# A decoder layer on 8 cores: block B0 summed beside kv, C's convolution as a step behind a block's taps, later W_ada sums from block 8

## The diff under test

Three things. (1) Block B0's weights are loaded and split beside kv's (behind kv's four units, ahead of the W_ada units of h), in a place of their own: kv's splits are packed in the first part of the ring. Its 24 matmuls are made three at a time, with each part k of kv, into another bank (M2); its convolution stands behind ql's product, and kd (dt, rotary key, normed latent) behind that. The fill pieces start at block 1 in place of 0, and the links come one block later. (2) C's convolution (8 VectorE instructions) leaves the step that folds `cw` and is a step `c_conv` of its own, two blocks' ends later, behind that block's SiLU in the list. (3) ADA_FROM is 8 in place of 5: the 32 later sums with W_ada begin at block 8.

```diff
+KV_LEN = KV_ROWS * KVD
+EARLY_SPLITS = KV_UNITS + 1
-ADA_FROM = 5
+ADA_FROM = 8
...
-    order += [("mm", "ql", 0, 0, 2), ("ev", "ql", 0), ("kd",)]
+    order += [("mm", "ql", 0, 0, 2), ("ev", "ql", 0)]
...
-    links = [[("fold", "ql", 0)], [("qrms",)], [("qrep",), ("lat_t",)], [("uq",), ("dt_own",)],
-             [("qn_t",), ("dt_sum",), ("qr_t",)], [("uk",), ("kr_t",), ("seg",)]]
+    links = [[], [("fold", "ql", 0)], [("qrms",), ("dt_own",)], [("qrep",), ("lat_t",)], [("uq",), ("dt_sum",)],
+             [("qn_t",), ("qr_t",)], [("uk",), ("kr_t",), ("seg",)]]
...
             if step[1] == "cw":
-                later[1].append(("ct",))
+                later[1].insert(0, ("ct",))
+                behind[1].append(("c_conv",))
...
-        if fill and filled * Y_FILL < (at + 1) * pieces_in:
+        if at and fill and filled * Y_FILL < (at + 1) * pieces_in:
             filled += 1
             fill_in()
         order.append(("silu", kind, f))
+        if at == 0:
+            order.append(("kd",))
+        order += behind.pop(0)
+        behind.append([])
...
-        _units = [("kv", 0, _h, False) for _h in range(KV_UNITS)]
+        _units = [("kv", 0, _h, False) for _h in range(KV_UNITS)] + [("B", 0, 0, False)]
...
+def split_before(s):
+    if s >= EARLY_SPLITS + RING:
+        return s - RING
+    if s >= EARLY_SPLITS:
+        return [SPLIT_AT["kv", 0, _p] for _p in range(1, KV_UNITS)][s - EARLY_SPLITS] \
+            if s < EARLY_SPLITS + KV_UNITS - 1 else SPLIT_AT["B", 0, 0]
+    return None
+
+def split_at(s):
+    if STREAM[SPLITS[s]][0] == "kv":
+        return STREAM[SPLITS[s]][2] * KV_LEN
+    return (RING - 1 if s < EARLY_SPLITS else (s - EARLY_SPLITS) % RING) * UNIT
...
+    def pre_bank(n):
+        return (W[(n - 1) % 2], w_free[(n - 1) % 2], (n - 1) // 2 + 2) if n else (M2, S["b0_free"], 1)
...
             # TensorE, step kv, for each k
+                    b0 = SPLIT_AT["B", 0, 0]
+                    if k == 0:
+                        lo_ready(pe, b0)
                     pe.wait_ge(S["h_lo"], k + 1)
                     for tb in range(TB):
                         for n, (hx, wx) in enumerate(((hhi, whi), (hhi, wlo), (hlo, whi))):
...
-            elif kind == "pre":
+                    for m, (wx, hx) in enumerate(((whi, hhi), (whi, hlo), (wlo, hhi))):
+                        ins = pe.matmul(M2[:, :], half_of(wx, b0, k * P, P), hx[:, k, :], start=k == 0 and m == 0,
+                                        stop=k == KC - 1 and m == 2)
+                    if k == KC - 1:
+                        ins.then_inc(S["w_done"], 1)
+            elif kind == "pre" and step != ("pre", "B", 0):
...
+                if name == "cw" and u0 == 0:
+                    pe.wait_ge(S["b0_free"], 1)
...
             # ScalarE, step kv
-                for tb in range(TB):
+                for tb in (2, 3, 0, 1):
...
             # VectorE, step kv_in
-                for s in range(KV_UNITS):
+                for s in range(EARLY_SPLITS):
                     lo_of(dve, s, S["w_lo"])
...
             # VectorE: the eight instructions of C's convolution, from "fold" of cw
+            elif kind == "c_conv":
+                for part in range(2):
+                    taken(dve, ("fold", "cw", 0), part)
+                ...
```

More of the change, by code:

```diff
@@ L153, in steps @@
     later = [[] for _ in range(8)]
+    behind = [[], []]
     def fill_in():
@@ L228 @@
         _units = [(_s[0], 0, _h, True) for _h in range(2)]
-    elif _s[0] == "pre":
+    elif _s[0] == "pre" and _s != ("pre", "B", 0):
         _units = [(_s[1], _s[2], 0, False)]
@@ L243, in split_of @@
     if step[0] == "kv":
-        return SPLIT_AT["kv", 0, KV_UNITS - 1]
-    if step[0] == "pre":
+        return EARLY_SPLITS - 1
+    if step[0] == "pre" and step != ("pre", "B", 0):
         return SPLIT_AT[step[1], step[2], 0]
     return None
+def split_before(s):
[9 more added lines that the diff above has]
+    return (RING - 1 if s < EARLY_SPLITS else (s - EARLY_SPLITS) % RING) * UNIT
 def of_later_ada(u):
@@ L272 @@
     _last = _last if _n is None else _n
-    _to = min(_last + RING - (KV_UNITS - 1 if _s[0] == "kv" else 1), len(SPLITS) - 1)
+    _to = min(_last + RING - (2 if _s[0] == "kv" else 1), len(SPLITS) - 1)
     while _to >= 0 and any(STREAM[_u][3] and UNIT_STEP[_u] + LAND_STEPS > _i and STREAM[_u][0] != "ada"
@@ L283 @@
     elif _i < ORDER.index(("kv",)):
-        _to = KV_UNITS - 1
+        _to = EARLY_SPLITS - 1
     SPLIT_BY.append(max(_to, SPLIT_BY[-1] if SPLIT_BY else -1))
@@ L503, in program @@
                  "q_sq", "q_inv", "q_n", "qr_v", "s_neg", "s_exp", "p_norm", "cv_acc", "cv_out",
-                 "cv_tap", "kv_used", "kv_done", "turn_done", "turn_free", "b_own_v", "xdt_v", "xd_v",
+                 "cv_tap", "b0_free", "kv_used", "kv_done", "turn_done", "turn_free", "b_own_v", "xdt_v", "xd_v",
                  "st_done", "st_v", "cb_m",
@@ L547, in unit_len, with half_of @@
         return UNIT_USED.get(STREAM[SPLITS[s]][0], UNIT)
+    def half_of(w, s, c0, n):
+        at = split_at(s) + c0
+        return w[:, :, :].rearrange("p r n -> p (r n)")[:, at:at + n]
     def hi_of(act, s):
         landed(act, SPLITS[s])
-        if s >= RING:
-            used(act, SPLITS[s - RING])
+        if split_before(s) is not None:
+            used(act, SPLITS[split_before(s)])
         n = unit_len(s)
-        act.activation(whi[:, s % RING, 0:n], raw[:, SPLITS[s] % RAW, 0:n], ACT.Copy).then_inc(S["w_hi"], 1)
+        act.activation(half_of(whi, s, 0, n), raw[:, SPLITS[s] % RAW, 0:n], ACT.Copy).then_inc(S["w_hi"], 1)
     def lo_of(eng, s, done):
@@ L558, in lo_of @@
         n = unit_len(s)
-        eng.tensor_tensor(wlo[:, s % RING, 0:n], raw[:, SPLITS[s] % RAW, 0:n],
-                          whi[:, s % RING, 0:n].bitcast(F32), ALU.subtract).then_inc(done, 1)
+        eng.tensor_tensor(half_of(wlo, s, 0, n), raw[:, SPLITS[s] % RAW, 0:n],
+                          half_of(whi, s, 0, n).bitcast(F32), ALU.subtract).then_inc(done, 1)
     def free_a(pe, step, n=0):
@@ L582, in gemm_bank_free @@
         if (name, n) in TAIL_GEMMS:
-            pe.wait_ge(w_free[TAIL_GEMMS.index((name, n)) % 2], len(PRE_ORDER) // 2 + 1)
+            b = TAIL_GEMMS.index((name, n)) % 2
+            pe.wait_ge(w_free[b], (len(PRE_ORDER) - b) // 2 + 1)
         before = [i for i in range(j) if gemm_bank(*GEMM_ORDER[i]) is gemm_bank(name, n)]
@@ L736, in _ @@
                         lo_ready(pe, s)
+                    b0 = SPLIT_AT["B", 0, 0]
+                    if k == 0:
+                        lo_ready(pe, b0)
                     pe.wait_ge(S["h_lo"], k + 1)
-                    at_k = slice(k % KV_ROWS * KVD, (k % KV_ROWS + 1) * KVD)
                     for tb in range(TB):
                         for n, (hx, wx) in enumerate(((hhi, whi), (hhi, wlo), (hlo, whi))):
-                            ins = pe.matmul(outs[tb][:, 0:KVD], hx[:, k, tb * P:(tb + 1) * P], wx[:, s % RING, at_k],
+                            ins = pe.matmul(outs[tb][:, 0:KVD], hx[:, k, tb * P:(tb + 1) * P],
+                                            half_of(wx, s, k % KV_ROWS * KVD, KVD),
                                             start=k == 0 and n == 0, stop=k == KC - 1 and n == 2)
@@ L750, in _ @@
                 lo_ready(pe, s)
-                pe.wait_ge(w_free[n % 2], n // 2 + 1)
-                out = W[n % 2]
+                out, freed, count = pre_bank(n)
+                pe.wait_ge(freed, count - 1)
                 for k in range(KC):
-                    cols = slice(k * P, (k + 1) * P)
                     for m, (wx, hx) in enumerate(((whi, hhi), (whi, hlo), (wlo, hhi))):
-                        ins = pe.matmul(out[:, :], wx[:, s % RING, cols], hx[:, k, :], start=k == 0 and m == 0,
+                        ins = pe.matmul(out[:, :], half_of(wx, s, k * P, P), hx[:, k, :], start=k == 0 and m == 0,
                                         stop=k == KC - 1 and m == 2)
@@ L1044, in _ @@
                 last = vcol("conv_w", (TAPS - 1) * CONV_BLOCKS + f)
-                act.activation(cv[:, n % CV, :], W[n % 2][:, :], ACT.Identity, scale=last,
+                act.activation(cv[:, n % CV, :], pre_bank(n)[0][:, :], ACT.Identity, scale=last,
                                bias=vcol("conv_b", f)).then_inc(S["cv_acc"], 1)
@@ L1050, in _ @@
                 splits(at)
-                act.wait_ge(w_free[n % 2], n // 2 + 2)
+                _, freed, count = pre_bank(n)
+                act.wait_ge(freed, count)
                 act.activation(cv[:, n % CV, :], cv[:, n % CV, :], ACT.Silu).then_inc(S["cv_out"], 1)
@@ L1277, in _ @@
                 dve.wait_ge(S["cv_acc"], n + 1)
-                place, src = cv[:, n % CV, :], W[n % 2]
+                place, (src, freed, _) = cv[:, n % CV, :], pre_bank(n)
                 for m in range(2 * (TAPS - 1)):
@@ L1286, in _ @@
                                                    place[:, t0:t1], ALU.mult, ALU.add)
```

(25 more changed lines are left out.)

## The program it belongs to

```python
mod = silu(c) @ W_ada + b_ada            # shift1, scale1, gate1, shift2, scale2, gate2
h   = RMSNorm(x) * (1 + scale1) + shift1
q_lat, kv_lat, k_rope, z, xBC, dt, gate_a, gate_b = split(h @ W_in)
A   = MLA(q_lat, kv_lat, k_rope) @ W_oA              # causal attention, 8 heads
X, B, C = split(silu(causal_conv4(xBC) + b))         # 2048, 1024, 1024 channels
Bo  = Mamba2_SSD(z, X, B, C, dt) @ W_oB              # 8 groups, 32 heads
mix = (sigmoid(gate_a) * A + sigmoid(gate_b) * Bo) @ W_out
x   = x + gate1 * RMSNorm(mix)
h2  = RMSNorm(x) * (1 + scale2) + shift2
x   = x + gate2 * RMSNorm(relu(h2 @ W1)^2 @ W2)      # d_model 1024, d_ff 4096
```

## The kernel as it stood

| | before |
|---|---|
| median of 3 | 451.32 us (450.7 to 451.44) |
| profiled execution, its own time | 451.9 us |
| its span, slowest core (core 4) | 450.1 us; all cores 443.1 to 450.1 |
| TensorE matmuls busy | 403.2 us (90%) |
| VectorE / ScalarE / GpSimd busy | 211.9 / 134.1 / 109.1 us |
| moved by DMA | 119.13 MB, mean 265 GB/s |
| chain that ended last | PE 64%, issue 17%, DMA 10%, DVE 7% |

### One profiled run, no edit

How to read it: one execution, slowest core, us unless ns; L and a number is a source line. 1 busy time by engine, 2 the same in 40 slices (tenths; PEclk the granted TensorE clock), 3 DMA queues, 4 the chain that set the end, 5 groups by cost and what they waited for, 6 DMA issues and landing times.

```text
span 450.1 us, 5345 instructions; the slowest of 8 cores (443.1 to 450.1 us)
## 1 busy us (share of the span) xinstructions
PE 403.2 (90%) x1933; PEld 239.8 (53%) x1933; DVE 211.9 (47%) x441; ACT 134.1 (30%) x219; POOL 109.1 (24%) x79
## 2 busy tenths in 40 slices
PE   3347699999889999999999999999999995999974
PEld 1346556647726576766667677774445342333311
DVE  4799153543924756747559689556610113000001
ACT  3655554425162242223233232323121011111000
POOL 0187452414403244333226262101000000000000
PEclk9999989999958999999999999999999996999999
DMA  7999999785635869988789878949998899999992
GB/s 159 330 330 324 322 320 339 241 234 159 188 94 171 268 216 265 283 256 262 244 242 296 246 225 263 290 166 260 332 333 289 256 315 336 333 337 327 329 329 80
DMA packets 33580, 119.13 MB, mean 265 GB/s; under 512 B 3857, under 2 KB 4497, under 8 KB 33554
## 3 DMA queue, kind: packets, MB, share of 16 engines
q1 hardware_dynamic: 33554, 118.78, 84.6%
HBM read 118.51 MB, written 0.26 MB: 264 GB/s over the span
## 4 chain that ended last, share of the span: by engine, by line
PE 64%; issue 17%; DMA 10%; DVE 7%; ACT 1%; POOL 0%; SPq 0%; DVEq 0%; POOLq 0%
PE bank L756 28%; PE bank L817 15%; DMA raw<-in_w 9%; PE bank L776 3%; PE c_ps L769 2%; PE bank L931 2%; PE bank L946 2%; PE bank L881 2%; DVE lat_t L1252 1%; PE bank L790 1%; PE bank L788 1%; DMA con<-in_con 1%; PE bank L932 1%; PE bank L825 1%; DVE raw L1195 1%
## 5 line engine op out<-in xcount | busy, mean ns | idle before, releaser
L756 PE MATMUL bank<-h_parts,whi 128*128 128x512 f32 x384 | 123.2, 403 | 2.7 <-POOL wlo L559 2.7
L559 POOL TENSOR_TENSOR wlo<-raw,whi 128x1024 fp32r<-128x1024 f32 x24 | 62.3, 2595 | 134.9 <-ACT whi L554 134.9
L756 PEld LDWEIGHTS bank<-h_parts,whi 128*128 128x128 f32 x384 | 71.2, 191 | 34.0 <-issue 16.3
L756 PE MATMUL bank<-h_parts,wlo 128*128 128x512 f32 x192 | 75.6, 394 | 0.0
L1285 DVE SCALAR_TENSOR_TENSOR cv<-bank,vec,cv 128x255 f32<-128x255 f32 (+1 forms) x144 | 58.3, 472 | 18.8 <-ACT cv L1045 18.8
L1195 DVE CUSTOM_DVE_ANT_0 raw<-raw,c_rep,vec 128x1024 f32<-128x1024 f32 x32 | 52.1, 1658 | 0.0
L817 PE MATMUL bank<-raw,h_own 128*64 128x512 f32 (+1 forms) x192 | 42.5, 570 | 0.0
L756 PEld LDWEIGHTS bank<-h_parts,wlo 128*128 128x128 f32 x192 | 36.6, 190 | 8.1
L1243 DVE TENSOR_SCALAR ms_own<-bank 128x1 f32<-128x1 f32 x3 | 0.5, 155 | 74.7 <-PE bank L986 74.7
L554 ACT ACTIVATE whi<-raw 128x1024 fp32r<-128x1024 f32 (+1 forms) x28 | 28.3, 1015 | 15.1 <-DMA raw<-in_w 15.0
L1052 ACT ACTIVATE cv<-cv 128x512 f32<-128x512 f32 x24 | 15.2, 633 | 54.9 <-DVE cv L1285 54.9
(11 more groups left out here) (235 smaller groups left out, 501.6 us busy)
## 6 DMA issues: line engine op xcount, KB each, us to landing
raw<-in_w SPq DMA_DIRECT2D x169, 512.0 KB, 9.4
late<-in_w SPq DMA_DIRECT2D x48, 512.0 KB, 17.9
xt<-in_xt SPq DMA_DIRECT2D x4, 512.0 KB, 8.4
raw<-in_w SPq DMA_DIRECT2D x4, 352.0 KB, 11.0
con<-in_con SPq DMA_DIRECT2D x1, 454.0 KB, 18.6
x_own<-in_xo SPq DMA_DIRECT2D x1, 256.0 KB, 17.6
out<-tmp SPq DMA_DIRECT2D x2, 128.0 KB, 1.9
row<-in_row SPq DMA_DIRECT2D x1, 160.0 KB, 17.6
```

Of the source, the lines that this page charges most:

```text
L559: eng.tensor_tensor(wlo[:, s % RING, 0:n], raw[:, SPLITS[s] % RAW, 0:n], whi[:, s % RING, 0:n].bitcast(F32), ALU.subtract).then_inc(done, 1)
L756: ins = pe.matmul(out[:, :], wx[:, s % RING, cols], hx[:, k, :], start=k == 0 and m == 0, stop=k == KC - 1 and m == 2)
```

## Timing with the edit

New time over old: 0.9865, so faster.

| | before | after |
|---|---|---|
| median | 451.38 us (450.7 to 451.74, 4 runs) | 445.64 us (444.72 to 445.95, 4 runs) |
| ratio | | 0.9865, 95% interval 0.9843 to 0.9888 |
| span of the profiled execution, slowest core | 450.1 us | 444.2 us |
| mean of the 8 cores' spans in it | 447.6 us | 439.8 us |
| TensorE / VectorE busy | 403.2 / 211.9 us | 399.3 / 205.8 us |

The change saves 5.7 us where 11.9 were forecast. Of the 28 executions of the experiments' kernels, 10 took 4 to 14% longer than the fastest of the same kernel, with cores of one die or both at a mean granted clock of 0.81 to 0.95; the times here, and the cores whose spans and lines are shown, are free of that, though of the first experiment only one execution in six was.

A forecast was written before the change was run, and what follows sets the result against it. TensorE waits for loads and weight splits to about 65 us, is almost never idle to about 300, and loads set the end from about 350. Savings of 5.9 and up to 9.5 us, 15.4, less 3 to 4, gave 439.5 us, range 433 to 447.

The forecast's parts named there:

- B1 should start near 56 us, and everything behind comes one block sooner: At the start of B1, with B0 loaded earlier: 8.75 us sooner, less C's piece done later, leaves 5.9 us.
- B0's own 24 matmuls fill waits between the parts of h: Beside kv: B0's matmuls use TensorE's waits for the parts of h, so they fill idle time.
- The delay of h: B0's earlier load delays h by about 1.5 us, which the 2.7 us wait ahead of B0 absorbs.
- The second term: Convolution behind the taps and no sums with W_ada there: most of the loss goes, up to 9.5 us.
- That two things had to move for it: The saving of up to 9.5 us was forecast for moving C's convolution and the W_ada sums together.
- I take off 3 to 4 us: Deduction from 15.4 us: links a block later may leave a short wait; loads and VectorE fuller from block 8 on.
- The step that carries a gain before 300 us to the end: Last loads start only as blocks free buffers, so what blocks save before 300 us should reach the end.
- the two terms: The savings from the early B0, 5.9 us, and from moving convolution and sums, up to 9.5 us: 15.4 us.
- The way to the other side: New wait behind B0/kv or at the convolution's new place drops the clock for 15 us: 453 us; slower, chance 0.07.
- the first saving: Loading B0 earlier, beside kv, brings B1 and everything behind it one block sooner: 5.9 us.

The follow-up runs named there:

- the first experiment: The changed kernel with ScalarE's splits of X0 and X1 put behind the kv banks' evacuation and B0's convolution: 439.4 us (one time), ratio 0.972.

## Afterwards

### Why the prediction was right in its direction and too large in its size

**The outcome.** 451.4 us became 445.6 us, ratio 0.9865 (0.9843 to 0.9888). The forecast was 439.5 us with 433 to 447 as range: direction and range held, but a little under half of the forecast gain came. The main cause of the measured gain is a single wait of TensorE near 124 us, 2.84 us long, behind VectorE's queue of sums with W_ada and C's convolution, and the low clock that followed it. With block B0 left as it was and only these two moved, the kernel took 445.1 us (ratio 0.9847, 0.9797 to 0.9897), as much as the whole change gained within the width of the interval.

**The step that failed: "B1 should start near 56 us, and everything behind comes one block sooner", 5.9 us.** It asked only when the weights of B1, the block behind B0, land and are split. They were indeed early: ScalarE split them at 53.43 us and their low part was done at 56.98. It did not ask whether B1's bank is free. In the changed order ScalarE had the split of the next block's weights (X0's) ahead of the evacuation of kv's banks, and X0's load came at 58.98 us. TensorE waited 5.29 us and started B1 at 60.92 us in place of 56.33: these 4.6 us are what the term lacks. ScalarE did not take the evacuation first: in its timeline it stood idle for 4.51 us with four filled banks behind X0's split. B1 then ran at a granted clock of 0.50 from 60.92 to about 66 us and took 8.21 us in place of 5.66, but block B0 in the kernel before had run slowly in the same way, at 0.57 from 56 to 60 us. X0 started only 4.2 us sooner, with a piece of 2.8 us still owed: 1.35 us gained in the trace of the slowest core.

**That the saving was there to be had is shown.** With the splits of X0 and X1 put behind the evacuation and behind B0's convolution, and nothing else changed, X0 started at 66.7 us in place of 72.1, and the kernel took 439.4 us. That is one time only; on the same chip the kernel before took 452.1 us and the kernel with only the sums and the convolution moved 445.1, so the early B0 was worth 5.7 us there. With only X0's split moved it took 442.15 us, ratio 0.9791 (0.9742 to 0.9839). So the loads, with a DMA share of 0.99 and 1.01 from 56 to 70 us in these two, were not what held B1 back in the changed kernel. The size of 5.9 us came out for that order, in part by luck: B1 started at 58.07 us and not near 56, since it waited 2.03 us for its low part, but on the core read the clock stayed at 1.00 behind this wait, and B1 ran in 5.8 us.

**"B0's own 24 matmuls fill waits between the parts of h": right.** They are 5.66 us of work at a granted clock of 1.00, as the block at 67.53 us took the earlier trace rows. Kv and ql's product ended at 55.6 us with B0 inside, against 53.6 us without it, and TensorE's waits for the parts of h beside kv fell from 3.3 to 1.5 us. The delay of h, put at 1.5 us, was 1.05 us for its last part.

**The second term, 9.5 us, rests on the right rows and was over-sized.** It is the wait of 2.84 us and the low clock of the 15 us behind it, (1 - 0.55) x 15 = 6.7 us by an estimate from the earlier trace rows (it takes the time lost as the share of the clock that is missing; three of B1's matmuls took 1.28 us at 0.50 and 0.69 us at 1.00 in the changed kernel), both taken as gone altogether. No run shows the 9.5 us: with this part alone changed the time fell by 7.0 us (452.06 to 445.1 us). On the slowest core of the changed kernel (core 4) the wait fell to 0.73 us, in two pieces, and the clock of 125 to 140 us rose from 0.55 to 0.77, which is 0.22 x 15 = 3.3 us by the same estimate: 5.4 us together. On core 0 the clock was 1.00 there (its span was 437.5 us), on core 4 it fell again at 131 us, and the slowest core sets the time (444.2 us). The mean of the eight spans fell by 7.8 us, more than the time did. The kernels with only this part changed show the same: with only the sums moved, the slowest core had 1.00 from 125 to 140 us but 0.82 from 110 to 125, where core 4 before had 0.99.

**That two things had to move for it: not so.** The prediction named the convolution and the sums as one saving. Moving only the sums gave ratio 0.9852 (0.98 to 0.9903), moving only the convolution 0.9862 (0.9818 to 0.9906), moving both 0.9847 (0.9797 to 0.9897). The two stood one behind the other on VectorE ahead of the same taps, 4.7 us of sums and 7.3 us of convolution. TensorE waited 2.84 us for the end of both. Without the sums the taps began 3.5 us sooner, without the convolution 7 us, and in both TensorE's waits there were 0.34 and 0.39 us. So taking away either is enough, and the second removal adds nothing that shows.

**"I take off 3 to 4 us" for links and fuller later blocks: no sign of it.** TensorE was busy 159 of 160 us from 134 to 294 us, as it had been from 140 to 300, and the 6.3 us gained by 318.77 us were still 5.9 us at the end. The step that carries a gain before 300 us to the end, through buffers that come free sooner, held. On the slowest core the two terms gave 1.35 and 5.4 us in place of 15.4 together, 8.7 us less; the deduction made up for a part of that with a reason that did not occur. That the time still fell inside the range, near its upper end, is in that part luck.

**The way to the other side (453 us)** named a new wait behind B0 beside kv with a lower clock after it. That wait came, with 5.29 us and a clock of 0.50, but it only ate most of the first saving and cost the later loads nothing.

### What to carry to other kernels

When work is moved ahead on one engine, list what each engine now has in its program between two steps, and look for an instruction that waits for a load ahead of one that frees a bank. Here a look-ahead that was harmless with one split in it cost a wait of 5 us with two. When several items stand in a row ahead of the same consumer, compare what each delays it by with the wait it causes: here taking away either item, 4.7 us of sums or 7.3 us of convolution, was enough against a wait of 2.84 us, and the second bought nothing that shows. And do not count a low clock as regained on every core when the wait ahead of it goes: here five cores of eight regained it from 125 to 140 us, three only in part, and the slowest core sets the time.

### What the runs showed of the hardware that was not expected

The granted clock fell on core 4 of the changed kernel at 131 us though TensorE had waited only 0.34 and 0.39 us in the five microseconds before; on core 0 of the same execution, with the same two waits, it stayed at 1.00 from 125 to 140 us. Windows of core 4 (us, busy us of PE, PEld, DVE, ACT, POOL, granted clock, DMA share, GB/s):

```profile
130.00:131.00 1.00, 0.69 (x2) 0.32 (x3) 0.00 (x0) 0.74 (x2) 0.00 (x0) 1.00 1.05 283
131.00:132.00 1.00, 1.00 (x2) 0.22 (x1) 0.00 (x0) 0.42 (x1) 0.00 (x0) 0.54 1.22 201
132.00:133.00 1.00, 1.00 (x2) 0.00 (x0) 0.00 (x0) 0.17 (x1) 0.00 (x0) 0.50 0.32 33
```

The stretch ahead of the fall holds 32 matmuls of 64 columns, four of 128, and products on 64 of the 128 rows, so what stood ahead of it is thin work as well as short waits (TensorE was busy 4.27 of the 5 us from 126 to 131 us, on core 0 the same). In another run it fell with no wait ahead of it. In the kernel before with only the sums moved, the clock of core 0 fell to 0.50 at 108.5 us though no wait of TensorE is recorded from 80 to 117 us; ahead of the fall stood 34 matmuls of 32 to 128 columns, back to back, from 104.9 to 108.4 us. Core 4 of that execution did the same work and kept 1.00.

Nor does the same work with the same waits always bring the fall. In the changed kernel the clock of 125 to 140 us was 0.77 on cores 2, 4 and 7 and 1.00 on the other five. With C's convolution put back behind the fold, it was 1.00 on all eight, though the wait of 0.39 us was 0.6 us there on the slowest core (core 7). What decides between the cores, no run here tells.
